# Reordering the transfer queue of a state-space stage: loads first, then the input, then the output

## The chip, the cores and the metric

The kernel runs on one core of a Trainium2 chip. The metric is the device time of one execution in microseconds (us). A core has a matrix engine (TensorE, PE in the views), a vector engine (VectorE, DVE), a scalar engine (ScalarE, ACT), a general engine (GpSimd, POOL) and a sync engine (SyncE, SP) that only issues transfers. Each takes its own list of instructions in order; semaphores tie the lists together. Transfers (DMAs) are issued by SP and by ACT; an issuing engine that waits for a semaphore holds back every transfer behind it in its list.

## The reference, cut to what matters

Two model blocks run one after the other on a sequence of 512 tokens of width 1024. The first mixes an SSD branch and an S5 branch, the second has convolution, neighbourhood attention and an FFN, with two layers. The change lies inside the S5 branch of the first block:

```python
bu_re = einsum('blgh,gph->blgp', u, bb_re)          # u: 64 groups of 16 channels, 64 complex states
bu_im = einsum('blgh,gph->blgp', u, bb_im)
_, _, s_re, s_im = associative_scan(combine, (a_re, a_im, bu_re, bu_im), axis=1)
y = einsum('blgp,ghp->blgh', s_re, c_re) - einsum('blgp,ghp->blgh', s_im, c_im) + u * d_skip
y = gelu(y.reshape(bsz, length, D_S5), approximate=False)
v = y @ w_glu + b_glu                               # the stage behind this one
```

Beside it, and independent of it, runs part of the second block's conditioning, for both of its layers: `mod = silu(c) @ w_ada[l] + b_ada[l]`, a product of two rows with 96 blocks of weights of 512 KB each.

## The kernel before, in words

All activations stay in the core's memory, features on partitions. Weights stream through four buffers (`wraw`, slots 0 to 3) of 512 KB, in an order written out by hand: a block of weights is a unit, unit number modulo four is its slot. SP issues the load of a unit once the former unit of the slot has been consumed.

The S5 branch is a loop over eight tiles i of 128 channels (`s5_pe`, `s5_act`, `s5_dve`, and the loop in `sync`), each tile with 8 groups. The scan is blocked: blocks of 8 tokens are dense products, and between blocks a scan runs on the vector engine. In what follows these names stand for a tile's steps:

- u(i): 8 small DMAs by SP that bring tile i's input, 33 KB each, into one of three buffers `u3` (L1144, `s5_load`). Their buffer was last read by the output product of tile i - 3, which they wait for.
- tables(i): 12 vector operations that make the tile's matrices `ba` and `cab` (L1163 to L1175).
- bat(i), k(i): TensorE turns `ba` (L1246) and makes the short kernel `ka` (L1255); ACT copies both out (L1323, L1327).
- moves(i): ACT issues 8 DMAs that lay the kernel out as `mt` (L1337).
- w(i): TensorE products of `bat` with u(i) (L1266), then scan(i) on the vector engine (L1200 to L1215).
- y1(i), y2(i): the two halves of the output product (L1279 from the scan, L1287 from `mt` and u(i)); then gelu(i) on ACT (L1358) and 8 DMAs by ACT that write the tile out to memory (L1364).
- back(i): one DMA by SP that reads the tile back in another layout into `yf`, 256 KB (L1151, `s5_y_back`); it waits until the 8 writes have landed. Then hi(i) on ACT (L1341) and lo(i) on the vector engine (L1220) split it into two parts for the products of the next stage.

In the gaps TensorE consumes conditioning units, eight in each round i but the last: a0 to a7 (L579, `ada_pe`); SP loads them with `load_ada` (L2180). With four slots the load of a(j) needs a(j - 4) consumed: a4 to a7 of a round need a0 to a3 of the same round, and a0 to a3 need a4 to a7 of the round before.

The engines' orders in round i are these. None of them is touched by the change:

- TensorE: a0, a1, y1(i), a2, y2(i), a3, w(i+1), a4, bat(i+2), a5, a6, k(i+2), in some rounds a turn of finished conditioning rows (L608), a7.
- DVE: scan(i), one operation on `ka` for tile i+1, lo(i-1), tables(i+2).
- ACT: in some rounds three copies of conditioning rows (L590), moves(i+1), hi(i-1), gelu(i), the 8 writes of tile i, the copies of tile i+2.

The first two lines that make the order of ACT and DVE matter are these:

```python
1341:         act.activation(hhi[:, i], yf[:, i % 2], ACT.Copy).then_inc(f_h.sem, 1)
1219:         dve.wait_ge(f_h.sem, f_h.past("hi", i))
```

The code of the transfer queue is `sync`, of which L2198 to L2206 are the loop that is changed.

Of the kernel before, what the change touches and what calls it, by code (L numbers as in the profile page):

```python
# [26 lines left out]
NT = DM // P  # L27
# [35 lines left out]
ADA_SSD = 36  # L63
ADA_HEAD = 4
# [53 lines left out]
def build(nc, A, out, ud, yd, pd):  # L118
# [73 lines left out]
    def raw_round(g, i=0, rb=0):  # L192

        return slot(g, i, rb)[1] + (N_ADA // R if g >= U_ADA else ADA_SSD // R if g >= U_OUT1 + R else 0)

    def ada_slot(u):

        return slot(U_ADA + u if u >= ADA_SSD else U_OUT1 + R + u)

    def loop(eng, n, body):  # L200
        if n == 1:
            body(0)
        else:
            with eng.Fori(0, n) as i:
                body(i)
# [933 lines left out]
    def s5_load(sp, i):  # L1139

        if i >= 3:
            sp.wait_ge(f_y.sem, f_y.past("y", i - 3))
        for k in range(LB):
            sp.dma_start(u3[i % 3][16 * k:16 * k + 16], ud[i].rearrange("(g h) (k c) -> k h g c", g=8, k=LB)[k]).then_inc(s_u3[i % 3], 16)  # L1144

    def s5_y_back(sp, i):

        sp.wait_ge(s_yw[i % 2], 128 * (i // 2 + 1))
        if i >= 2:
            sp.wait_ge(f_l.sem, f_l.past("lo", i - 2))  # L1150
        sp.dma_start(yf[:, i % 2], yd[i % 2]).then_inc(s_yr[i % 2], 16)  # L1151
# [985 lines left out]
    with nc.Block() as setup:  # L2137
        @setup.gpsimd
        def _(pool):
            for s in every_steps:  # L2140
                s.credit(pool)
            for s in range(R):
                pool.nop().then_inc(unit_done[s], 1)
                pool.nop().then_inc(acc_free[s], 1)

    with nc.Block() as block:
        @block.sync
        def _(sp):
            sp.dma_start(pm[:, 0:3], A["s5_lam"]).then_inc(s_5in, 16)
            for h in range(4):  # L2150
                sp.dma_start(xin[:, 2 * h:2 * h + 2], A["x0T"][:, 2 * h:2 * h + 2]).then_inc(s_in[h], 16)

            def load(g, row, i=0, rb=0):

                s = g % R
                if g >= R:
                    sp.wait_ge(lo_done[s], raw_round(g, i, rb))
                sp.dma_start(wraw[:, s], A["stream"][row]).then_inc(landed[s], 16)

            def segment(g, row, n):  # L2160

                loop(sp, n // R, lambda i: [load(g + j, i * R + (row + j), i, 1) for j in range(R)])
                for j in range(n - n % R, n):
                    load(g + j, row + j)

            for g in range(R):
                load(g, g)
            sp.dma_start(bin5[:, :], A["s5_bc"][:, 0:2]).then_inc(s_5b, 16)
            sp.dma_start(cst[:, 256:], A["consts"][:, 256:]).then_inc(s_more, 16)
            segment(R, R, U_OUT1 - R)  # L2170
            sp.wait_ge(e_pv.sem, e_pv.past("kept"))
            sp.wait_ge(e_pa.sem, e_pa.past("mag"))
            sp.dma_start(pd, kept[:, :]).then_inc(s_kept, 16)
            segment(U_OUT1, U_OUT1, R)

            def load_ada(u):

                s, rnd = ada_slot(u)
                sp.wait_ge(lo_done[s], rnd)
                sp.dma_start(wraw[:, s], A["w_ada"][u]).then_inc(landed[s], 16)  # L2180

            for u in range(ADA_SSD):
                load_ada(u)
            sp.wait_ge(s_kept, 16)
            sp.wait_ge(n_lo.sem, n_lo.past("lo", 2 * NT - 1))
            sp.dma_start(ks[:, :], pd).then_inc(s_back, 16)
            sp.dma_start(cc5[:, :], A["s5_bc"][:, 2:4]).then_inc(s_5c, 16)
            sp.dma_start(d5[:, :], A["s5_d"]).then_inc(s_5c, 16)
            for b in range(2):
                sp.wait_ge(s_uw[b], 16 * (NT // 2))  # L2190
            for i in range(2):
                s5_load(sp, i)
            segment(U_OUT1 + R, U_OUT1 + R, U_ADA - U_OUT1 - R)


            for u in range(ADA_SSD, ADA_SSD + ADA_HEAD):
                load_ada(u)
            for i in range(NT):  # L2198
                a = ADA_SSD + ADA_HEAD + 8 * i
                for j in range(8):  # L2200
                    if i + 1 < NT:
                        load_ada(a + j)
                    if j == 1 and i:
                        s5_y_back(sp, i - 1)
                    if j == 3 and i + 2 < NT:
                        s5_load(sp, i + 2)  # L2206
            s5_y_back(sp, NT - 1)
            segment(U_ADA, U_ADA, N_B1 - U_ADA)
            segment(N_B1, N_B1, N_LAYER)
            segment(N_B1 + N_LAYER, N_B1, N_LAYER)  # L2210
            for j in range(8):
                load(U_KV + j, N_B1 + N_LAYER + 8 + 3 * (j % 4) + 1 + j // 4)
            segment(U_KV + 8, N_B1 + N_LAYER, N_LAYER)
            sp.wait_ge(n_fin.sem, n_fin.past("fin", 2 * NT - 1))
            sp.dma_start(out, res[:, :]).then_inc(s_out, 16)
            sp.wait_ge(s_out, 16)
# [316 lines left out]
```

## Time and profile before

| what | value |
|---|---|
| median of three runs | 3289.7 us (3285.3 to 3290.55) |
| the profiled execution, its own time | 3290.55 us |
| its span, from first to last instruction | 3288.3 us |
| TensorE busy | 2891.8 us (88%) |
| DVE, ACT, POOL busy | 54%, 37%, 47% |
| mean granted TensorE clock | 0.934 of full speed |

A span is the time between the first and the last instruction of the profiled execution. The rows further down are lines of a view of its trace; times in them count from the start of the span. "busy" is time in which an engine computes; DMA-issuing instructions do not count as busy and stand in the rows with a "q" behind the engine (SPq, ACTq). The S5 loop's eight rounds lie between about 380 and 560 us of the span.

### The profile page before, as it was taken

The page shows a single profiled execution, that of the slowest core. Times are in us where ns is not written, and L with a number is a line of the kernel's source. Part 1 is how long each engine was busy: PE and PEld are TensorE (multiplying, and loading weights), DVE is VectorE, ACT ScalarE, POOL GpSimd, SP SyncE. Part 2 cuts the span into 40 slices and gives each one's busy share as a digit, 9 for nine tenths or more (in the row PEclk, how much of TensorE's full clock was granted, in tenths as well). Part 3 has the DMA queues.
Part 4 walks back from the last instruction along what each step waited for, and adds up shares of the span by engine and source line. Part 5 has one row for each costly group of instructions (what it writes and reads, how often), then busy time and mean ns, then how long its engine had stood idle before and what let it go on. Part 6 is the DMA issues. An engine that isn't in the chain of part 4 may idle for free.

```text
span 3288.3 us, 44321 instructions
## 1 busy us (share of the span) xinstructions
PE 2891.8 (88%) x15992; PEld 2348.8 (71%) x15992; DVE 1766.7 (54%) x2143; ACT 1232.1 (37%) x1778; POOL 1534.1 (47%) x773
## 2 busy tenths in 40 slices
PE   6999877989999786789789888999979898899997
PEld 6965634777787765689666666787767666677786
DVE  6854754353334557645479764523334986552424
ACT  4534221323323452454424432523342363253423
POOL 3442200424444485577477633444445774434443
PEclk9978878989999898899899998999989999999999
DMA  4225576313222323355322112322232211222222
GB/s 173 90 93 205 172 216 201 102 52 103 96 92 88 108 91 95 106 161 170 108 93 73 59 65 70 102 90 92 93 109 84 77 62 61 85 80 91 96 90 70
DMA packets 125811, 342.47 MB, mean 104 GB/s; under 512 B 37216, under 2 KB 45536, under 8 KB 125024
## 3 DMA queue, kind: packets, MB, share of 16 engines
q1 hardware_dynamic: 96800, 321.71, 30.1%
q10 hardware_dynamic: 28864, 18.76, 2.0%
q8 instruction: 97, 1.59, 0.2%
q14 instruction: 50, 0.41, 0.0%
HBM read 330.61 MB, written 7.45 MB: 103 GB/s over the span
## 4 chain that ended last, share of the span: by engine, by line
PE 64%; DVE 16%; DVEq 6%; ACT 5%; issue 3%; POOLq 2%; ACTq 2%; POOL 1%; DMA 1%; SPq 0%
PE ps L264 34%; PE ps L282 19%; DVE co L1869 4%; DVEq L1870 3%; PE ps L1977 2%; POOLq L1960 2%; DVE nacc L359 1%; PE ps L579 1%; DVE mv L2032 1%; ACTq L1337 1%; ACT whi L221 1%; DVE sm L1845 1%; DVE pex L1854 1%; PE ps L1605 1%; POOL wlo L229 1%
## 5 line engine op out<-in xcount | busy, mean ns | idle before, releaser
L229 POOL TENSOR_TENSOR wlo<-wraw,whi 128x1024 fp32r<-128x1024 f32 x493 | 1217.5, 2484 | 1629.5 <-ACT whi L221 1628.8
L221 ACT ACTIVATE whi<-wraw 128x1024 fp32r<-128x1024 f32 x493 | 518.1, 1054 | 633.9 <-PE ps L282 268.1
L264 PE MATMUL ps<-xhi,whi 128*128 128x512 f32 (+2 forms) x1728 | 565.2, 349 | 7.8 <-DVE fa L2089 4.4
L264 PE MATMUL ps<-xlo,whi 128*128 128x512 f32 (+2 forms) x1728 | 563.7, 348 | 0.0
L264 PE MATMUL ps<-xhi,wlo 128*128 128x512 f32 (+2 forms) x1728 | 354.0, 349 | 7.0 <-POOL wlo L229 7.0
L264 PEld LDWEIGHTS ps<-xhi,whi 128*128 128x128 f32 x1728 | 317.2, 189 | 54.1 <-ACT whi L221 5.5
L264 PEld LDWEIGHTS ps<-xlo,whi 128*128 128x128 f32 x1728 | 317.5, 189 | 43.8
L264 PEld LDWEIGHTS ps<-xhi,wlo 128*128 128x128 f32 x1728 | 281.9, 189 | 51.5 <-POOL wlo L229 7.9
L1869 DVE SCALAR_TENSOR_TENSOR co<-ub,vec,co 128x512 f32<-128x512 f32 (+1 forms) x234 | 289.9, 1278 | 6.1 <-issue 0.4
L264 PE MATMUL ps<-hhi,whi 128*128 128x512 f32 (+1 forms) x616 | 223.1, 369 | 4.1 <-DVE gt L2029 3.3
L264 PE MATMUL ps<-hlo,whi 128*128 128x512 f32 (+1 forms) x616 | 222.4, 368 | 0.0
L2087 DVE SCALAR_TENSOR_TENSOR fa<-ps,vec,fa 128x511 f32<-128x511 f32 (+1 forms) x132 | 87.1, 660 | 209.8 <-ACT fa L2064 209.7
L1605 PE MATMUL ps<-xhi,whi 128*128 128x512 f32 (+1 forms) x528 | 189.6, 372 | 6.9 <-DVE ub L1881 4.8
L1606 PE MATMUL ps<-xlo,whi 128*128 128x512 f32 (+1 forms) x528 | 182.1, 358 | 0.0
L282 PE MATMUL ps<-hhi,whi 128*128 128x512 f32 (+1 forms) x456 | 141.0, 396 | 38.9 <-DVE fa L2089 29.0
L939 DVE SCALAR_TENSOR_TENSOR res<-ps,mod,res 128x512 f32 (+1 forms) x64 | 48.0, 749 | 227.0 <-PE ps L282 122.3
L1963 POOL TENSOR_TENSOR co<-co,ct 128x512 f32<-128x512 f32 (+1 forms) x126 | 151.0, 1199 | 17.9
L2064 ACT ACTIVATE fa<-ps,vec 128x512 f32<-128x512 f32 (+1 forms) x132 | 93.1, 706 | 155.5 <-PE ps L264 151.7
L282 PE MATMUL ps<-xhi,whi 128*128 128x512 f32 (+2 forms) x448 | 130.5, 392 | 16.9 <-ACT xhi L376 15.4
L264 PE MATMUL ps<-hhi,wlo 128*128 128x512 f32 (+1 forms) x616 | 140.4, 369 | 0.4 <-POOL wlo L229 0.4
L282 PE MATMUL ps<-hlo,whi 128*128 128x512 f32 (+1 forms) x456 | 135.2, 390 | 0.0
L1961 POOL TENSOR_TENSOR ct<-ub,vec 128x512 f32<-128x512 f32 (+1 forms) x126 | 126.1, 1000 | 19.0 <-issue 10.0
(322 smaller groups left out, 4965.4 us busy)
## 6 DMA issues: line engine op xcount, KB each, us to landing
wraw<-stream SPq DMA_DIRECT2D x493, 512.0 KB, 3.4
wraw<-w_ada SPq DMA_DIRECT2D x96, 512.0 KB, 4.6
biasb<-attn_bias ACTq DMA_DIRECT2D x32, 256.0 KB, 3.2
xin<-x0T SPq DMA_DIRECT2D x4, 528.0 KB, 6.4
s_u<-uk ACTq DMA_DIRECT2D x8, 264.0 KB, 3.1
res<-x0T ACTq DMA_DIRECT2D x1, 2048.0 KB, 8.8
s_y<-yk ACTq DMA_DIRECT2D x64, 32.0 KB, 4.7
yf<-s_y SPq DMA_DIRECT2D x8, 256.0 KB, 3.6
```

The source lines that it names most:

```text
L221: act.activation(whi[:, s], wraw[:, s], ACT.Copy).then_inc(hi_done[s], 1)
L229: pool.tensor_tensor(wlo[:, s], wraw[:, s], whi[:, s].bitcast(F32), ALU.subtract).then_inc(lo_done[s], 1)
L264: last = pe.matmul(ps[:, bank, 0:b - a], w[:, s, kt], x[:, kt, c0 + a:c0 + b], start=start, stop=stop)
L282: last = pe.matmul(ps[:, bank, 0:b - a], w[:, s, kt], x[:, kt, c0 + a:c0 + b], start=start, stop=stop)
L1605: pe.matmul(o, whi[:, s, kt], xhi[:, kt, 0:p.T], start=kt == 0, stop=False)
L1606: pe.matmul(o, whi[:, s, kt], xlo[:, kt, 0:p.T], start=False, stop=False)
L1869: dve.scalar_tensor_tensor(o, ub[:, m, k:k + p.T], colr(f"dw{p.l}", 1, k * 4 + m), o, ALU.mult, ALU.add)
L1870: dve.drain()
L1961: pool.tensor_tensor(ct[:, 0:T], ub[:, m, k:k + T], colr(f"dw{l}", 1, k * 4 + m).to_broadcast([P, T]), ALU.mult)
L1963: ins = pool.tensor_tensor(o, o, ct[:, 0:T], ALU.add)
L2064: act.activation(fa[:, j, k, 0:T], ps[:, s, 0:T], ACT.Identity, scale=col(f"fw1{l}", t + 22 * k), bias=col(f"fb{l}", t + 22 * k)).then_inc ...
L2087: dve.scalar_tensor_tensor(o[:, 1:T], ps[:, s, 0:T - 1], col(f"fw0{l}", t + 22 * k), o[:, 1:T], ALU.mult, ALU.add)
```

## The change

Only SP's list is reordered. Before, the loads of a round were interleaved: a0, a1, back(i-1), a2, a3, u(i+2), a4 to a7. After, a round's SP list is: a0 to a7, u(i+1), back(i-1). Each round fetches the input of the next tile rather than of the tile after it. The same DMAs are issued, with the same waits on each; the loop's instructions on the other engines are the same, in the same order.

```diff
             for i in range(NT):
-                a = ADA_SSD + ADA_HEAD + 8 * i
-                for j in range(8):
-                    if i + 1 < NT:
-                        load_ada(a + j)
-                    if j == 1 and i:
-                        s5_y_back(sp, i - 1)
-                    if j == 3 and i + 2 < NT:
-                        s5_load(sp, i + 2)
+                if i + 1 < NT:
+                    for j in range(8):
+                        load_ada(ADA_SSD + ADA_HEAD + 8 * i + j)
+                if 0 < i < NT - 1:
+                    s5_load(sp, i + 1)
+                if i:
+                    s5_y_back(sp, i - 1)
             s5_y_back(sp, NT - 1)
```

SP's list around round 2, before. Rows of L2180 are loads of conditioning units, w_lo0 to w_lo3 the semaphores that count units consumed of each slot; L1144 is u, L1151 is back. The first row is a7 of round 1:

```order
L2180 DMA wraw<-w_ada 128x1024 [waits w_lo0]
L2180 DMA wraw<-w_ada 128x1024 [waits w_lo1]
L2180 DMA wraw<-w_ada 128x1024 [waits w_lo2]
L1151 DMA yf<-s_y 128x512 [waits s5_y_written1]
L2180 DMA wraw<-w_ada 128x1024 [waits w_lo3]
L2180 DMA wraw<-w_ada 128x1024 [waits w_lo0]
L1144 DMA u3a<-s_u 16x8x66 [waits s5_output]
L1144 DMA u3a<-s_u 16x8x66 x7
L2180 DMA wraw<-w_ada 128x1024 [waits w_lo1]
```

The last row is a4 of round 2; the L1151 row is back(1), and the L1144 rows are u(4).

The same engine and place after the change. The first row is a3 of round 2, the last a0 of round 3:

```order
L2180 DMA wraw<-w_ada 128x1024 [waits w_lo0]
L2180 DMA wraw<-w_ada 128x1024 [waits w_lo1]
L2180 DMA wraw<-w_ada 128x1024 [waits w_lo2]
L2180 DMA wraw<-w_ada 128x1024 [waits w_lo3]
L2180 DMA wraw<-w_ada 128x1024 [waits w_lo0]
L1144 DMA u3a<-s_u 16x8x66 [waits s5_output]
L1144 DMA u3a<-s_u 16x8x66 x7
L1151 DMA yf<-s_y 128x512 [waits s5_y_written1]
L2180 DMA wraw<-w_ada 128x1024 [waits w_lo1]
```

The eight loads now stand together. Behind a7 of the round come the eight DMAs of u(3), where u(4) stood behind a3, and behind them back(1), which stood behind a1.

## Rows read from the trace of the kernel before

**Rows 1.** Busy time by engine in stretches of the S5 loop; PEclk is the granted clock.

```profile
core 0: us, PE busy (x) PEld busy (x) DVE busy (x) ACT busy (x) POOL busy (x), PEclk, DMA share, GB/s
...
424.00:448.00 24.00, 17.92 (x208) 8.02 (x204) 14.52 (x24) 3.37 (x7) 0.00 (x0) 0.76 0.80 223
...
472.00:496.00 24.00, 18.20 (x212) 8.72 (x208) 14.52 (x24) 5.72 (x10) 0.00 (x0) 0.72 0.71 220
```

**Rows 2.** Chain of waits, two rounds: start us, us, what.

```profile
447.37 0.62 ACTq L1337
...
448.04 0.64 ACT hhi L1341
448.70 0.69 DVE hlo L1220
...
457.57 1.97 PE ps L1246 x8
...
472.55 0.64 ACT hhi L1341
```

**Rows 3.** Timeline of ACT: hi(0) and hi(5), first and last of six.

```profile
423.42 0.63 ACT L1341 ACTIVATE hhi<-yf 128x512 fp32r<-128x512 f32 x1 [4.08 <-issue]
...
545.61 0.63 ACT L1341 ACTIVATE hhi<-yf 128x512 fp32r<-128x512 f32 x1 [5.05 <-issue]
```

**Rows 4.** Timeline of SP (start us, us, what), rounds 3 and 4.

```profile
461.81 0.37 SPq L1151 DMA_DIRECT2D yf<-s_y  x1
...
487.19 4.13 SPq L2180 DMA_DIRECT2D wraw<-w_ada  x2
491.37 5.13 SPq L1144 DMA_DIRECT2D u3a<-s_u  x8
496.55 13.58 SPq L2180 DMA_DIRECT2D wraw<-w_ada  x6
```

**Rows 5.** The eight DMAs back (L1151): from issue to landing.

```profile
DMA to landing us min/median/max: 2.6/3.6/4.1
```

**Rows 6.** Timeline of TensorE in round 4.

```profile
491.75 1.16 PE L1279 MATMUL ps<-spv,cab 64*64 64x64 f32 x64
492.84 1.03 PE L579 MATMUL ps<-wraw,cs 128*2 128x512 f32 x4
493.80 1.15 PE L1287 MATMUL ps<-u3a,mt 128*64 128x64 f32 x32
495.28 1.03 PE L579 MATMUL ps<-wraw,cs 128*2 128x512 f32 x4 [0.33 <-DMA wraw<-w_ada]
496.23 1.15 PE L1266 MATMUL ps<-u3b,bat 128*64 128x65 f32 x32
```

**Rows 7.** Timeline of TensorE: start of y2 in rounds 2 and 6, first and last of five.

```profile
445.29 1.15 PE L1287 MATMUL ps<-u3b,mt 128*64 128x64 f32 x32
...
540.87 1.15 PE L1287 MATMUL ps<-u3a,mt 128*64 128x64 f32 x32
```

**Rows 8.** The DMAs of u (L1144): issue time in ns, and from issue to landing.

```profile
L1144 SPq DMA_DIRECT2D u3a<-s_u x48: 429/458/1902, 339.5 to 520.7; - x48
...
DMA to landing us min/median/max: 2.2/4.5/8.4
```

**Rows 9.** Timeline of TensorE in round 1.

```profile
416.18 1.16 PE L1279 MATMUL ps<-spv,cab 64*64 64x64 f32 x64
420.63 1.03 PE L579 MATMUL ps<-wraw,cs 128*2 128x512 f32 x4 [3.29 <-DMA wraw<-w_ada]
...
423.75 1.73 PE L579 MATMUL ps<-wraw,cs 128*2 128x512 f32 x4 [0.32 <-DMA wraw<-w_ada]
```

**Rows 10.** Timeline of TensorE at the loop's end.

```profile
560.60 1.65 PE L282 MATMUL ps<-hhi,whi 128*128 128x512 f32 x3 [4.75 <-ACT mod L600]
```

**Rows 11.** What TensorE waited for, 380 to 580 us: us in total, times, longest.

```profile
PE ps L579 <- DMA wraw<-w_ada: 24.9, 14, 4.2
```

**Rows 12.** The 8 DMAs of u(2), issued from 387 us on.

```profile
DMA to landing us min/median/max: 6.1/6.8/8.4
```

## The prediction

> **What bounds the kernel now.** I read the windows over the S5 loop first, because the change touches nothing else. TensorE is busy 18 of 24 us there, DVE 14.5, ACT 3 to 6, and the granted clock is 0.72 to 0.76, a mix of the two levels (1.2 and 2.4 GHz) [rows 1]. No engine is full: the loop is a chain that goes round once per tile.
>
> The chain of waits names its links, one round of it [rows 2]: ACT issues the last of the eight moves at 447.37 us, hi(1) follows at 448.04, lo(1) on DVE at 448.70, then the 12 vector operations of tables(4) (they stand behind lo in DVE's list), bat(4) on TensorE at 457.57, two conditioning units, k(4), the copies on ACT, the moves again, and hi(2) at 472.55. From hi to bat are 9.5 us, from hi to hi 24.5. Hi runs from 423.42 (tile 0) to 545.61 (tile 5), five intervals of 24.4 us on average [rows 3].
>
> What matters is what ends the wait before hi. It is ACT's own moves, not the data: back(2) is issued at 461.81 [rows 4] and the DMAs back land within 4.1 us, 3.6 in the median [rows 5], so by 465.9 at the latest, and hi(2) starts at 472.55. Back has some 7 us to spare, and u(i+1), fetched a whole round early, has more. These two reserves are what the change spends.
>
> **The change part by part.** It adds and removes no instruction. It moves back(i-1) from behind a1 to behind a7, and u from two tiles ahead to one tile ahead, also behind a7. The load of a7 waits until TensorE has consumed a3 of the same round, because they share a slot. So SP stands still, with u(i+1) and back(i-1) behind it, until a3 is done. And TensorE's next instruction behind a3 is w(i+1), which needs u(i+1); ACT's next after the moves is hi(i-1), which needs back(i-1), with gelu(i) behind it; DVE's next is lo(i-1), with tables(i+2) behind it, for which bat(i+2) waits. Both transfers are now in the open. The waits end one after the other, and hi's ends last: u(i+1) is issued ahead of back(i-1), but after hi come another 9.5 us before bat, while w and a4 take some 2 to 4 us and fit into that.
>
> The new round, counted from hi(i-2):
> - To the end of a3 in round i. In round 4, y1 starts at 491.75, a2 at 492.84, y2 at 493.80, a3 at 495.28 after 0.33 us of waiting for its weight, and w(5) at 496.23 [rows 6], that is 23.7 us after hi(2), 23.35 without the wait, and 2.1 us after the start of y2 without it. In rounds 2 and 6, y2 starts at 445.29 and 540.87 [rows 7], 2.75 and 4.74 us ahead of hi(1) and hi(5). With the interval of 24.4 that gives 24.4 - 2.75 + 2.1 = 23.8 and 24.4 - 4.74 + 2.1 = 21.8. The mean of the three is 23.0. Nothing on this stretch gets later: its weights a0 to a3 are issued no later than before.
> - SP sees the semaphore and issues a7: 0.5 us (bounds 0.4 and 0.6; the two issues of a2 and a3 in round 4 are 4.13 us with the wait between them, and the next entry starts 0.05 us behind [rows 4]; the issue itself I put at 0.35).
> - Eight issues of u: 5.13 us in round 4, where ACT issues its moves at the same time [rows 4]; one is 0.429 at least and 0.458 in the median [rows 8], so eight are 3.4 to 3.7 undisturbed. In the new place ACT has finished its moves. I take 4.4, between the median and the row; bounds 3.4 and 5.1.
> - back(i-1) lands: 2.6 to 4.1 us [rows 5]. It now follows a 512 KB weight by some 4.5 us and eight small DMAs directly. I take 3.3.
>
> Sum: 23.0 + 0.5 + 4.4 + 3.3 + 0.1 until hi starts = 31.3 us, against 24.4: +6.9 per round. The bounds are 21.8 + 0.4 + 3.4 + 2.6 = 28.2 and 23.8 + 0.6 + 5.1 + 4.1 = 33.6, the upper one with another 2 us if TensorE comes out of its longer idle time at the lower clock level: a conditioning unit takes 1.03 us at the higher clock [rows 6] and 1.73 where it does not [rows 9], and three or so stand on the path. So +3.8 to +11.2 per round. The five intervals from hi(0) to hi(5) give 5 x 6.9 = +34.5.
>
> The rule of the Trainium skill that gives a price here stands in "DMA: Bandwidth & Descriptors", section "Anatomy of one DMA — SWDGE (gpsimd) path": a transfer costs about 2.0 us fixed plus its bytes over 436 GB/s, fitted on transfers issued by GpSimd. For the 256 KB of back it gives, as an estimate, 2.6 us, which agrees with the minimum of [rows 5] but not with its median of 3.6. By the rule the sum would be 0.7 us less in each of six rounds, 3327 instead of 3331.
>
> The first round has its own sum, to hi(0). Before, a2 in round 1 waited 3.29 us for its weight [rows 9], since its load stood behind back(0), which stood waiting for the writes of tile 0. After, that load goes out earlier, so a3 is done about 421 rather than 425.4: y1 starts at 416.18, and y1, a2, y2 and a3 take 4.2 us without waits, plus 0.6 for a late weight. Hi(0) then starts at 421 + 0.5 + 4.4 + 3.3 + 0.1 = 429.3 against 423.42 [rows 3]: +5.9. Bounds +3 and +10 (all of the old wait is kept).
>
> Behind hi(5) nothing is moved: gelu(6), the writes, back(6), hi(6), gelu(7), back(7) follow as before, and the next stage starts at 560.60 after ACT's last copy [rows 10]. Only w(7), which ran before hi(5), now runs beside it, and puts scan(7) and y(7) late by 0 to 2 us; I take 0.7.
>
> What is gained: a2 to a6 go out earlier. TensorE waited 24.9 us for weights in the loop, 14 times [rows 11], but none of those waits stands in the chain of [rows 2], where TensorE's part runs from bat to the copies on ACT. I count them at nothing beyond the first round.
>
> Total: 34.5 + 5.9 + 0.7 = +41.1. Against the profiled execution's own time of 3290.55 (span 3288.3 and 2.25 around it) that is 3331.6; that execution is the highest of the three, 0.85 above the median of 3289.7, so I say 3331.
>
> **The rivals.**
> - The transfers land slowly. The only time that u was issued amid a run of weights it took 6.1 to 8.4 us to land, 6.8 in the median [rows 12], and a7 is now directly ahead of u. If back comes in behind that at 6.8 us instead of 3.3, each of six rounds is 3.5 longer: 3331 + 21 = 3352. Against it: SP has stood still before a7, so few weights are queued.
> - Only u is late, and back stays hidden. Then u lands at 23.0 + 0.5 + 3.9 + 4.5 [rows 8] = 31.9, w and a4 take some 1.8 each at the lower clock (a unit takes 1.73 [rows 9]), and bat(i+2) starts at 35.5 instead of 24.4 + 9.5 = 33.9: +1.6 per round, +10 in six, 3301. Against it: lo stands ahead of tables in DVE's list, and hi has only 7 us to spare.
> - Not slower: early weights are what counts. If the two transfers stayed within their reserves and the waits for weights at a2 and a3 in rounds 1 to 6 went, some 1 us a round would come back, 3285. It would decide where a3 is consumed more than 7 us earlier than now. Against it: y1 and y2 must be through before a3, and they are bound by the chain, not by weights.
> - The change does nothing, since SP was late anyway: 3290. The row of back(2) shows SP in time by 7 us, so this has next to no weight.
>
> **How the numbers follow.** My forecast, with its bounds around 3331, has a chance of 0.77, slow landing 0.15, only u late 0.05, not slower or nothing together 0.03. The forecast's own bounds are 3290.55 + 19 + 3 = 3313 and 3290.55 + 56 + 10 + 2 = 3359, with all terms at one end, which is unlikely. The range that leaves 2 in 10 out is 3315 to 3352. A measurement of this kernel tells about 0.2%, 6.6 us, from no change; slower by more than that has 0.96, within it 0.02, faster 0.02.
>
> **What would show it.** The first and last hi some 156 us apart instead of 122. In SP's timeline a7, eight DMAs of u and back in one block of about 5 us right behind a3, in six rounds. ACT idle before hi until yf lands, and DVE before lo. TensorE idle before w for 8 us, released by u, and before bat, released by the tables. If the intervals of hi stay near 24 us, the step that hi waits for back is wrong; if they grow by 3 or by 11, one of the last two terms was mis-sized. If the loop keeps its length but the next stage is longer, I have looked in the wrong place.

## The result and the profile after

| | before | changed |
|---|---|---|
| median, fastest to slowest | 3287.5 us (3282.05 to 3290.55) | 3339.32 us (3336.58 to 3340.97) |
| the profiled execution, its own time | 3290.55 us | 3346.49 us |
| its span | 3288.3 us | 3344.3 us |

The ratio is 1.0156 (95% interval 1.0142 to 1.017): 51.8 us slower by the medians. The forecast was +41, 3331 us with a range of 3315 to 3352. The profiled execution of the changed kernel lies above all four timed ones and the profiled pair differs by 56 us, so part of what is read from it below lies above the median difference; the timed medians decide on the size.

Where it went is told by the rows of hi, the ACT operation that first touches a tile's returned output. Timeline of ACT of the changed kernel, hi(0) and hi(5) (start us, us):

```profile
426.13 0.63 ACT L1341 ACTIVATE hhi<-yf 128x512 fp32r<-128x512 f32 x1 [13.20 <-DMA yf<-s_y]
...
595.68 0.63 ACT L1341 ACTIVATE hhi<-yf 128x512 fp32r<-128x512 f32 x1 [13.66 <-DMA yf<-s_y]
```

The five intervals are 169.6 us, where they were 122.2 [rows 3]: 33.9 a round instead of 24.4, +47.4. ACT now idles 13 to 15 us before each of these six hi until the data lands; before, no data was waited for there. Bat(0) starts at 378.39 in the one trace and at 373.46 in the other, so from bat(0) to hi(0) it was 45.0 us and is 52.7, +7.6; from hi(5) to the first product of the next stage 15.0 [rows 3, 10] and now 14.6, -0.4. The loop, from bat(0) to that product, is 54.6 us longer, and of the 56.0 us of the spans 1.4 is left for everything else. That is a net figure: bat(0) itself starts 4.9 us earlier and what follows the loop takes 6.3 us longer. In the traces of the ten experiments below the time outside the loop is anywhere from 3098 to 3110 us, so differences of that size are not put down to the change.

One round of it, the same events as in [rows 6] but a round earlier. Timeline of the changed kernel: a3, u, back, w(4), hi(2), lo(2), tables(5) begin, bat(5):

```profile
481.04 1.03 PE L579 MATMUL ps<-wraw,cs 128*2 128x512 f32 x4
482.48 4.49 SPq L1144 DMA_DIRECT2D u3a<-s_u  x8
487.07 0.37 SPq L1151 DMA_DIRECT2D yf<-s_y  x1
493.51 2.00 PE L1266 MATMUL ps<-u3a,bat 128*64 128x65 f32 x32 [11.44 <-DMA u3a<-s_u]
493.60 0.63 ACT L1341 ACTIVATE hhi<-yf 128x512 fp32r<-128x512 f32 x1 [14.04 <-DMA yf<-s_y]
494.26 0.69 DVE L1220 TENSOR_TENSOR hlo<-yf,hhi 128x512 fp32r<-128x512 f32 x1 [16.20 <-ACT hhi L1341]
494.87 0.69 DVE L1163 TENSOR_TENSOR t<-ks 128x512 f32<-128x512 f32 x1
...
503.13 1.12 PE L1246 MATMUL ps<-cst,ba 128*128 128x128 f32 x4 [5.82 <-DVE cab L1172]
```

SP's block of u and back stands right behind a3, as forecast. Two engines wait for it, TensorE for u and ACT for back, and both are let go within 0.1 us. From hi to bat it is again 9.5 us. What was not forecast is the time from the issue of back to hi, 6.5 us, where [rows 5] have at most 4.1 from issue to landing.

What the waits sum to, 380 to 640 us of the changed kernel (us in total, times, longest):

```profile
PE ps L1266 <- DMA u3a<-s_u: 40.1, 4, 11.4
PE ps L1246 <- DVE cab L1172: 38.1, 7, 6.6
PE ps L1266 <- DMA u3b<-s_u: 19.5, 2, 9.8
...
PE ps L579 <- DMA wraw<-w_ada: 2.9, 5, 1.0
```

```profile
ACT hhi L1341 <- DMA yf<-s_y: 88.3, 7, 15.3
```

TensorE's largest entry is its wait for u, 59.6 us in six rounds, twice and more the 24.9 us for weights that it used to have [rows 11] and that are now down to 2.9. Which of the two waits sets the time is not told by these sums.

### The profile page after: what moved, and what is told of

Read it like the earlier page. It is cut to its first block, busy times and chain, and to the rows that moved or that the text cites. A ratio compares the mean times of both kernels' runs of the same rounds, so it can differ in the third digit from the quotient of the medians.

```text
span 3344.3 us, 44321 instructions
## 1 busy us (share of the span) xinstructions
PE 2899.1 (87%) x15992; PEld 2353.6 (70%) x15992; DVE 1768.0 (53%) x2143; ACT 1231.6 (37%) x1778; POOL 1531.5 (46%) x773
## 4 chain that ended last, share of the span: by engine, by line
PE 63%; DVE 16%; DVEq 6%; ACT 4%; issue 3%; DMA 3%; POOLq 2%; POOL 1%; SPq 1%; ACTq 0%
PE ps L264 33%; PE ps L282 19%; DVE co L1869 4%; DVEq L1870 3%; PE ps L1977 2%; PE ps L579 2%; POOLq L1960 2%; DVE nacc L359 1%; DVE mv L2032 1%; DMA wraw<-w_ada 1%; ACT whi L221 1%; DVE sm L1845 1%; DVE pex L1854 1%; DMA yf<-s_y 1%; POOL wlo L229 1%
```

## The experiments

Two questions were open: what makes the landing longer (theory A: a transfer's own time; theory B: the weights queued ahead of it), and which of the two late transfers costs the time. All ratios are to the kernel before on the same chip, with 95% intervals; "round" is a fifth of the time from hi(0) to hi(5) in the trace.

| kernel | ratio | medians differ by, us | round, us | back, issue to landing, median us |
|---|---|---|---|---|
| changed | 1.0156 (1.0142 to 1.0170) | +51.8 | 33.9 | 4.7 |
| only back moved | 1.0142 (1.0111 to 1.0174) | +47.7 | 32.7 | 6.7 |
| only u moved | 1.0086 (1.0059 to 1.0113) | +28.5 | 27.6 | 3.8 |
| a7 behind back | 1.0142 (1.0113 to 1.0172) | +46.1 | 31.9 | 4.4 |
| back ahead of u | 1.0132 (1.0097 to 1.0167) | +42.2 | 31.5 | 7.3 |
| a4 to a7 behind back | 1.0113 (1.0097 to 1.0130) | +38.6 | 30.5 | 2.7 |
| a7 behind, no gate | 1.0132 (1.0115 to 1.0149) | +46.7 | 32.7 | 5.2 |
| changed, lo last | 1.0067 (1.0048 to 1.0087) | +20.6 | 25.2 | 4.4 |
| before, hi first | 0.9925 (0.9900 to 0.9949) | -24.2 | 19.6 | 2.6 |
| before, lo last | 0.9944 (0.9927 to 0.9960) | -16.9 | 19.9 | 3.0 |
| before, both | 0.9937 (0.9917 to 0.9956) | -23.8 | 18.7 | 2.6 |

The medians in the last column are over all eight DMAs back, two of which run in a quiet queue at the loop's end.

**One half of the change each.** Only back moved:

```diff
-                    if j == 1 and i:
-                        s5_y_back(sp, i - 1)
                     if j == 3 and i + 2 < NT:
                         s5_load(sp, i + 2)
+                if i:
+                    s5_y_back(sp, i - 1)
```

> Only back(i-1) is moved behind a7; u(i+2) stays behind a3 as in the kernel before. Theory A (a transfer has its own landing time, 4.5 us or so, whatever is queued): the round is 23.5 to the end of a3, about 1.5 for a4 to a7 and the semaphore, 4.5 to land, so 29.5 against 24.4: about +28 us over the kernel before. Theory B (a late transfer lands behind the weights queued ahead of it): a4 to a7, 2 MB, are issued in one run directly ahead of back, which then lands in 7 to 8 us: round 32 to 33, +40 to +47. A third, that only u matters: no change.

Measured +47.7 us, just above the +40 to +47 of theory B, and a round of 32.7, as it says. Here a4 to a7 are issued in one run directly ahead of back, and hi(2) waits for it. Timeline of SP and ACT of this kernel in round 3:

```profile
480.40 5.39 SPq L1144 DMA_DIRECT2D u3b<-s_u  x8
485.83 2.04 SPq L2180 DMA_DIRECT2D wraw<-w_ada  x4
487.98 0.39 SPq L1151 DMA_DIRECT2D yf<-s_y  x1
...
494.55 0.63 ACT L1341 ACTIVATE hhi<-yf 128x512 fp32r<-128x512 f32 x1 [12.04 <-DMA yf<-s_y]
```

Six and a half microseconds from the issue of back to hi, with u in its old place (its eight issues hold up a4, so the four weights go out together). So back alone brings nine tenths of the loss.

Only u moved:

```diff
                     if j == 1 and i:
                         s5_y_back(sp, i - 1)
-                    if j == 3 and i + 2 < NT:
-                        s5_load(sp, i + 2)
+                if 0 < i < NT - 1:
+                    s5_load(sp, i + 1)
```

> Only u is moved (one tile ahead, behind a7); back(i-1) stays behind a1. Hi no longer waits for its data. By my account w(i+1) starts 11 us after the end of a3, as in the changed kernel, and w, a4 and bat follow: bat to the end of a3 13.4, u 11, w 2.0, a4 1.9, so a round of 28.3 against 24.4: +20 to +27 us over the kernel before. With u landing in 4.5 us, as before the change, the round is 26 and the sum +10. The rival that back alone is what costs says no change.

Measured +28.5 us, just above the expected +20 to +27, with a round of 27.6, a little under the expected 28.3. In the trace the loop is 21.2 us longer than before, 15.7 of it in the five intervals. TensorE's waits for u in this kernel (380 to 620 us):

```profile
PE ps L1266 <- DMA u3a<-s_u: 41.9, 4, 11.3
PE ps L1266 <- DMA u3b<-s_u: 17.9, 2, 10.2
PE ps L1246 <- DVE cab L1172: 7.3, 2, 4.9
```

These waits are the 60 us of the changed kernel again, at half of its loss, and bat waits for the tables twice instead of in every round. The halves do not add: 47.7 + 28.5 is 76, the whole is 51.8. Both delays run at the same time, and the longer one sets the round.

**What makes the landing long.** First, what the queue carries in round 3 of the changed kernel, where a7 goes out just ahead of u. Transfers issued from 482.4 to 483.1 us (KB each, us from issue to landing):

```profile
wraw<-w_ada SPq DMA_DIRECT2D x1, 512.0 KB, 8.4
u3a<-s_u SPq DMA_DIRECT2D x1, 33.0 KB, 6.9
```

Windows of one microsecond of the same kernel; the last three columns are the granted clock, the busy share of the DMA engines and GB/s (a share near 1 or above it is a full queue):

```profile
481.00:482.00 1.00, 0.98 (x6) 0.09 (x4) 0.00 (x0) 0.00 (x0) 0.00 (x0) 1.00 0.82 279
485.00:486.00 1.00, 0.00 (x0) 0.00 (x0) 0.00 (x0) 0.00 (x0) 0.00 (x0) 0.50 1.14 335
488.00:489.00 1.00, 0.00 (x0) 0.00 (x0) 0.00 (x0) 0.00 (x0) 0.00 (x0) 0.50 1.39 177
490.00:491.00 1.00, 0.00 (x0) 0.00 (x0) 0.00 (x0) 0.00 (x0) 0.00 (x0) 0.50 0.43 92
491.00:492.00 1.00, 0.00 (x0) 0.00 (x0) 0.00 (x0) 0.00 (x0) 0.00 (x0) 0.50 0.12 15
492.00:493.00 1.00, 0.00 (x0) 0.00 (x0) 0.00 (x0) 0.00 (x0) 0.00 (x0) 0.50 0.03 6
```

In the rows from 485 us on no engine computes, and the transfers run at full share until about 490 us; some 2.5 us after the queue has all but run dry, both waits end. Back lands when the backlog is through, not a fixed duration after its issue. The Trainium skill has the rule in "DMA: Bandwidth & Descriptors", section "Queues, rings and completion order": each DMA engine takes an issuing engine's descriptors in ring order, but a later one may finish before an earlier one. The rows agree with both halves. A7 takes 8.4 us and lands at about 490.5; back, issued 5 us behind it, lands 3 us behind it; but the first of the eight DMAs of u, issued at 482.5 and on its way for 6.9 us, lands at about 489.4, a us before a7.

Three kernels change only how much stands ahead. The first, with a7 behind back and SP's wait for a3 kept:

```diff
+                a = ADA_SSD + ADA_HEAD + 8 * i
                 if i + 1 < NT:
-                    for j in range(8):
-                        load_ada(ADA_SSD + ADA_HEAD + 8 * i + j)
+                    for j in range(7):
+                        load_ada(a + j)
+                    s, rnd = ada_slot(a + 7)
+                    sp.wait_ge(lo_done[s], rnd)
...
+                if i + 1 < NT:
+                    load_ada(a + 7)
```

> The changed kernel, with the load of a7 issued behind u and back instead of ahead of them; SP still waits for a3 at the same place, so u and back are released at the same moment. Theory B: 512 KB less are queued ahead, 1.5 us at 343 GB/s, and the issue of a7 (0.35) goes: six rounds of -1.8, about -11 us against the changed kernel, landing of back down from 5.2 to 3.7. Theory A: only the issue goes, -2 us.

Measured: round 31.9, 2.0 under the changed kernel; by the medians about 6 us less loss, with intervals that overlap. The round is that of theory B, but by other terms: from the issue of back to hi it is 4.6 us on average (rounds 2 to 6) instead of 5.3, where 3.7 was expected, and 0.9 of the 2.0 comes from an earlier release (23.3 us from hi to the first issue of u instead of 24.3; 0.4 of that is the issue of a7, which is now behind). The timed gain is half of what was expected and not certain by itself.

Then the same kernel with `range(4)` in place of `range(7)` and a4 to a7 all behind back:

> The changed kernel with a4 to a7 all issued behind u and back; SP still waits for the end of a3 before u, so the release is the same moment. Theory B (backlog): no weight is queued ahead any more, back lands in 3 us instead of 5.2, and the round is 23.9 + 4.3 + 3.0 + 0.1 = 31.3 against 33.9 changed and 31.9 with a7 alone behind: about -15 us against the changed kernel, +37 over the kernel before. Theory A (landing has a time of its own): no more than -2 against the changed kernel. If a4 to a6 cost nothing because they were through by then, it equals the one with a7 alone behind.

Measured: round 30.5, +38.6 us; the interval of the ratio lies below that of the changed kernel. The landing view of its DMAs back, and windows of one microsecond while u and back are on their way:

```profile
DMA to landing us min/median/max: 2.5/2.7/2.8
```

```profile
483.00:484.00 1.00, 0.00 (x0) 0.00 (x0) 0.00 (x0) 0.00 (x0) 0.00 (x0) 0.50 0.43 64
485.00:486.00 1.00, 0.00 (x0) 0.00 (x0) 0.00 (x0) 0.00 (x0) 0.00 (x0) 0.50 0.40 72
...
487.00:488.00 1.00, 0.68 (x13) 0.71 (x15) 0.00 (x0) 0.00 (x0) 0.00 (x0) 0.50 0.99 287
```

With nothing ahead of it on SP, back lands in 2.6 to 2.8 us in every round and u in about 2, and the DMA engines are less than half busy. In this round back is issued at 485.7 and the first of the weights 0.4 us behind it; by 487 the DMA engines are full again, and back still lands at 488.5. So the weights behind it in SP's list did not delay it; those ahead of it did. ACT's moves go out at their old place in this kernel too (478 to 483 us in this round), so they alone do not delay back either; they do swell the backlog where there is one (in round 3 of the changed kernel the last of them, 8 KB, took 9.8 us to land, here 2.0), and their part in it was not separated.

By the price rule in the Trainium skill, "DMA: Bandwidth & Descriptors", section "Anatomy of one DMA — SWDGE (gpsimd) path", 256 KB come to an estimate of 2.6 us, for a transfer issued by GpSimd. The 2.5 to 2.8 us here agree with it, though this DMA is issued by SP; the 4.5 to 6.5 us of the changed kernel, where the queue is not empty, do not.

The order of the two swapped, back directly behind a7:

```diff
-                if 0 < i < NT - 1:
-                    s5_load(sp, i + 1)
                 if i:
                     s5_y_back(sp, i - 1)
+                if 0 < i < NT - 1:
+                    s5_load(sp, i + 1)
```

> The changed kernel with back(i-1) ahead of the eight DMAs of u(i+1), both still behind a7. Theory A: back is issued 4.3 us earlier and lands in 5, hi comes 4.3 us earlier, then w becomes the later one (round 28.8): about -28 us against the changed kernel. Theory B: back now stands directly behind a7, which took 8.4 us to land in round 3, and cannot land ahead of it: about 1.4 us a round gained, -8 us.

Measured: +42.2, about 10 us under the changed kernel by the medians, with intervals that overlap, and back now takes 7.3 us in the median instead of 4.7. Issued 4.3 us earlier, it gains 2.4 a round, since it still stands behind a7. Theory A expected a gain of 28 us; the two intervals leave room for about 24 at most, so it falls, as it did with only back moved (+28 expected, +47.7 measured).

**The step of release.** The kernel with a7 behind back, without SP's wait for a3:

```diff
-                    s, rnd = ada_slot(a + 7)
-                    sp.wait_ge(lo_done[s], rnd)
```

> The changed kernel with a7 issued behind u and back and without SP's wait for a3 ahead of them: the gate is now a6, released by the end of a2. The account by steps: y2 and a3 (2.1 us) leave the stretch to the release, with the issue of a7 (0.35) and 1.5 us of its bytes, so a round of 33.9 - 2.1 - 0.35 - 1.5 = 30.0: about -23 us against the changed kernel, -12 against the one that differs from it by the wait alone. If the gate is not what releases back, it equals that one.

This expectation was wrong: round 32.7, no better than with the wait (31.9), where 30.0 was expected. The release did move: from hi to the first issue of u it is 21.5 us on average instead of 23.3. But the eight issues now fall into the time in which ACT issues its moves and take 5.2 us instead of 3.9, as they did in the kernel before [rows 4], and the time from the issue of back to hi grew from 4.6 to 5.9 (means of rounds 2 to 6), with a6 freshly ahead of it and the moves beside it. Which of the two made the landing longer is open. An earlier issue into a full queue was worth nothing.

**Which wait sets the round.** One edit on DVE, in the changed kernel:

```diff
-            if i:
-                s5_lo(dve, i - 1)
             if i + 2 < NT:
                 s5_tables(dve, i + 2)
+            if i:
+                s5_lo(dve, i - 1)
```

> The changed kernel with one edit on DVE: lo(i-1) behind tables(i+2) instead of ahead of them. If the late back costs its time only through lo, which holds up the tables in DVE's list, then hi and lo may be as late as they are and only u is left: the round falls from 33.9 to the 27.6 of the kernel in which only u was moved, about -24 us against the changed kernel, +28 over the kernel before. If TensorE's wait for u(i+1) is what costs (both were released within 0.1 us of each other), nothing changes.

Measured +20.6 us instead of +51.8, round 25.2, better than expected. Hi is nearly as late as it was: 9.0 us behind the first issue of u on average (rounds 2 to 6) instead of 9.6. Timeline of ACT of this kernel:

```profile
425.26 0.63 ACT L1341 ACTIVATE hhi<-yf 128x512 fp32r<-128x512 f32 x1 [13.60 <-DMA yf<-s_y]
...
551.16 0.63 ACT L1341 ACTIVATE hhi<-yf 128x512 fp32r<-128x512 f32 x1 [12.52 <-DMA yf<-s_y]
```

ACT still idles 12 to 15 us for back in every round, but the chain of waits of this kernel no longer runs over back, hi or lo. A stretch of round 3 (start us, us, what):

```profile
470.95 5.66 DMA u3a<-s_u
...
476.74 2.00 PE ps L1266 x32
478.74 1.64 PE ps L579 x4
480.38 1.02 PE ps L1246 x8
```

It goes over u, w, a4 and bat, and in the same way in every round from hi(0) to hi(5). So the late back costs its time by way of lo, which stands ahead of the tables in DVE's list. The order of two independent operations on one engine turned some 13 us of harmless waiting into 8.7 a round. What is left in a round is the wait for u. The round explains only part of the +20.6, though: the profiled execution is the fastest of four (3297.6 to 3307.9 us), and in it the loop is 11.3 us longer than before, 3.7 in the five intervals and 7.9 ahead of hi(0), about as in the changed kernel. The round is shorter than the 27.6 of the kernel with only u moved, where the chain of round 4 also holds 5.1 us of waiting for the weight of a3, whose load stands behind back:

```profile
487.37 5.09 DMA wraw<-w_ada
```

**The kernel before, better.** The prediction read that hi waited for ACT's moves and not for data. If so, hi ahead of the moves must gain:

```diff
-            if i + 1 < NT:
-                s5_move(act, i + 1)
             if i:
                 s5_hi(act, i - 1)
+            if i + 1 < NT:
+                s5_move(act, i + 1)
```

> The kernel before with one change on ACT: hi(i-1) ahead of moves(i+1). If in the kernel before hi waits for ACT's eight moves (5.5 us) and not for its data, lo and the tables start earlier, and the round is bound by bat, a5, a6, k, the copies and the tables, 18 us, or by the transfers (4.9 MB a round; 223 GB/s went at a share of 0.8), some 20 us: against 24.4, so -20 to -30 us under the kernel before. If hi waits for its data after all, no change.

Measured 3260.61 us, 24.2 less than the kernel before, round 19.6. Hi(0) and hi(5):

```profile
407.83 0.63 ACT L1341 ACTIVATE hhi<-yf 128x512 fp32r<-128x512 f32 x1
...
505.67 0.63 ACT L1341 ACTIVATE hhi<-yf 128x512 fp32r<-128x512 f32 x1 [0.17 <-DMA yf<-s_y]
```

The edit on DVE in the kernel before:

> The kernel before with lo(i-1) behind tables(i+2) on DVE. ACT's eight moves then no longer stand ahead of the tables through hi and lo: the same gain as from hi ahead of the moves, round about 19.6 to 21 against 24.4, -18 to -25 us. If the moves are needed for something else in the chain, less.

Measured -16.9 us, just short of the expected -18 to -25, with a round of 19.9. And both:

> The kernel before with both edits: hi(i-1) ahead of moves(i+1) on ACT and lo(i-1) behind tables(i+2) on DVE. Either alone takes hi off the chain; in the kernel with hi first, hi still waited 1.4 us for its data in two of the rounds, and TensorE 26 us for weights. So -24 to -28 us under the kernel before, no more than 4 better than hi first alone; if the transfers bind by then, equal to it.

Measured 3258.59 us, -23.8, at the edge of the expected -24 to -28 and no different from hi first alone within the intervals, though its round is 18.7. The chain of this kernel, a stretch of one round (start us, us, what), runs here over TensorE and a load of weights instead of the tables:

```profile
452.68 4.19 DMA wraw<-w_ada
...
456.91 1.03 PE ps L579 x4
457.94 1.02 PE ps L1246 x8
458.96 1.90 PE ps L579 x8
460.86 1.85 PE ps L1255 x32
```

All three of these kernels beat the two of the case.

## Why the prediction was right, and where it was not

- What bounds the loop: right. A chain once per tile, hi gated by ACT's moves; taking the moves out of the way gave -24.2 us.
- The release: right. SP's block follows a3 in all six rounds. From hi(i-2) to the first issue of u it is 24.3 us on average, where the sum had 23.5 (the end of a3 and a7's issue). This 0.8 is within the bounds. In the trace 0.5 of it is TensorE waiting for the weight of a2 or a3 (0.2 to 1.0 us in each of rounds 2 to 6), for which the sum had nothing.
- The eight issues: 4.3 us on average against 4.4. The size is right, but ACT had not quite finished its moves: in rounds 2 and 4, where they were over or ran 0.3 us into the issues, these took 3.8 to 3.9 us, and in rounds 1, 3 and 6, where they ran 0.9 to 1.4 us into them, 4.5 to 4.8.
- The landing: this is the term that was mis-sized. From the issue of back to hi it is 5.3 us on average in rounds 2 to 6 (4.5 to 6.5), and 3.4 was taken, from rows in which back followed one or two weights. In the new place SP has just run through a4 to a7, since the slots of a4 to a6 come free in the 5 us before u, so 2 MB are issued just ahead; in round 3 a6 and a7 have not landed when back is issued. The rival of slow landing named the effect, with +3.5 a round; the truth lies between the two, +1.9. What spoke against it in the prediction, that few weights are queued because SP has stood still, is the step that failed. The kernel with a4 to a7 out of the way has a round of 30.5 where the sum had 31.3, and +38.6 us where it had +41. It comes that close by terms that differ both ways: 23.9 to the first issue of u (the sum had 23.5, with a7's issue), 4.0 for the eight issues (4.4) and 2.7 from the issue of back to hi (3.4).
- The sum of a round: 24.3 + 4.3 + 5.3 = 33.9 against 31.3; five intervals +47.4 against +34.5. The 2 us that the upper bound kept for a lower clock are not in it: w took 2.00 us at a granted clock of 0.50 in round 3, where it took 1.15 [rows 6], but beside the tables.
- The first round: +7.6 against +5.9. The term's early load of a2 did come: from bat(0) on, a2 started 39.5 us in (it had been 42.2), and a3 41.9 (45.4).
- The end: -0.4 against +0.7.
- The rival that only u counts: wrong as such, but its mechanism exists. With back in time u costs +28.5 us, not the +10 it gave. The last DMA of u took 6.1 to 6.7 us to land in rounds 3 to 5 there, where the rival had 4.5, and in rounds 4 and 5 the weight of a3, behind back in SP's list, stands in the chain with another 5.1 and 4.3. A second cost lay hidden under the first, and it is what remains in a round when the first is mended.
- Early weights: TensorE's waits for them fell from 24.9 to 2.9 us, and the loop grew. Those that went were not on the chain; most of what is left is, as said above.

## What to carry to other kernels

A transfer whose wait is hidden today has a reserve; before moving it behind another engine's progress, compare the reserve (here some 7 us) with the stretch to the new release plus everything already queued ahead of it. Let nothing that waits for a transfer stand ahead of independent work on an in-order engine: the same two lines of lo and tables swapped were worth 31 us in the changed kernel and 17 in the one before. And an issuing order that lets bulk loads go as soon as their slots come free made the urgent transfer behind them, back, land only when the bulk was through.

## What the runs showed of the hardware

- A 256 KB read issued by SP landed in 2.5 to 2.8 us with nothing ahead of it on SP (a4 to a7 behind back), even with weights issued 0.4 us behind it. Behind weights of 512 KB each it landed in 4.5 to 6.5 us (the changed kernel), 5.8 to 7.9 (only back moved) and 6.9 to 8.7 (directly behind a7, back ahead of u).
- In round 3 of the changed kernel the waiting engines were released at 493.5 us, some 2.5 us after the share of the DMA engines had fallen from 1.39 (488 to 489 us) to 0.12 (from 491 us on).
- Transfers issued on one engine did not land strictly in order: a DMA of 33 KB issued right behind one of 512 KB landed about 1 us before it.
- Eight issues of 33 KB each took 3.8 to 3.9 us on SP where ACT was not issuing DMAs or hardly (the changed kernel, rounds 2 and 4), 4.5 to 4.8 where ACT issued for part of the time (rounds 1, 3 and 6), and 5.2 on average where the eight issues fell among ACT's moves (the kernel without SP's wait).
- The granted clock of TensorE was 0.50, the 1.2 GHz level, from about 485 us until w began, in each of the windows shown; it was 1.00 in the window from 481, in which a3 ran, and TensorE did nothing between a3 and w; the mean over the five intervals fell from 0.77 to 0.69.
